# The last part of an output product: weights packed in two tiles, results in three banks

### What is the reference?

```python
mixed = jnp.concatenate([o_a, o_b, o_c, o_d], axis=-1) @ w_out[l]   # 1024 x 1024
x = x + gt_a * mixed
h = rmsnorm(x, norm_ffn_g[l]) * (1.0 + sc_m) + sh_m
u = h @ w_up                                                        # conv_ffn
gate, val = jnp.split(u, 2, axis=-1)
```

### What was edited?

The last two slices of all eight tiles are loaded into two ring slots, four to a slot, as two full tiles `("mixedb", 0)` and `("mixedb", 1)`, each split by one instruction per engine, two tiles ahead, that is during the last two tiles of "mixed". The eight results go to banks 2, 0, 1 in turn. The splits of gate2 0 and val2 0 stand between the eight results, and the split of gate2 1 moves from ahead of the norm's factor into `write_h`.

```diff
-            out += PROJ + BESIDE + [("mixedb", o) for o in range(KT)]
+            out += PROJ + BESIDE + [("mixedb", h) for h in range(2)]
...
-PART = {"mixed": (0, 6), "mixedb": (6, KT)}
+MIXED_BANK = [2, 0, 1, 2, 0, 1, 2, 0]
+PART = {"mixed": (0, 6)}
...  TensorE
+    def mixed_rest(o):
+        name, b = ("mixedb", o // 4), MIXED_BANK[o]
+        n, bank = N[name], m.acc[b][:, :]
+        s, r = n % SPLIT, PLACE[name] % RING
+        e.wait_ge(*c.at("lo", n))
+        e.wait_ge(*c.at("acc_free", *state["acc"][b]))
+        state["acc"][b] = "mixedb", o
+        for j in range(2):
+            if o == 0:
+                mixed_ready(6 + j)
+            hi, lo = m.WH[:, s, 2 * (o % 4) + j, :], m.WL[:, r, 2 * (o % 4) + j, :]
+            e.matmul(bank, hi, m.O2BH[:, j, :], start=j == 0, stop=False)
+            e.matmul(bank, hi, m.O2BL[:, j, :], start=False, stop=False)
+            mm = e.matmul(bank, lo, m.O2BH[:, j, :], start=False, stop=j == 1)
+        mm.then_inc(*c.up("chunk_done", ("rest_done", o), *([("done", n)] if o % 4 == 3 else [])))
+
     for o in range(KT):
-        whole(chunk(("mixedb", o), m.O2BH, m.O2BL, k0=-6, ks=[6, 7], ready=mixed_ready if o == 0 else None))
+        mixed_rest(o)
...  ScalarE, write_h
+            if k == 2 and stage == "ffn2":
+                split_hi(N["gate2", 1])
...  ScalarE
     for o in range(KT):
-        whole(chunk(("mixedb", o), lambda o=o: square_mixed(o), nk=2))
-    split_hi(N["gate2", 1])
+        if o in (0, 4):
+            split_hi(N["mixedb", o // 4] + AHEAD)
+        square_mixed(o)
...  VectorE, write_h
+            if k == 4 and stage == "ffn2":
+                split_lo(N["gate2", 1])
...  VectorE
     def mixed_out(o):
+        e.wait_ge(*c.at("rest_done", o))
         e.wait_ge(*c.at("x_part", o))
-        e.scalar_tensor_tensor(m.xT[:, o, :], bank_of("mixedb", o), ...
+        e.scalar_tensor_tensor(m.xT[:, o, :], m.acc[MIXED_BANK[o]][:, :], ...
     for o in range(KT):
-        whole(chunk(("mixedb", o), lambda: mixed_out(o), nk=2))
-    split_lo(N["gate2", 1])
+        if o in (2, 5):
+            split_lo(N["mixedb", o // 4] + AHEAD)
+        mixed_out(o)
...  SyncE
+        if name[0] == "mixedb":
+            for i in range(4):
+                e.dma_start(m.WR[:, r, 2 * i:2 * i + 2, :], m.d["weights"][TILE["mixed", 4 * name[1] + i]][:, 6:KT, :]).then_inc(
+                    *c.up(f"landed{r}", *([("landed", place)] if i == 3 else []), by=16))
+            return
```

More of the change, by code:

```diff
@@ L89 @@
 BESIDE = ([("mixed", o) for o in range(3)] + [("phi", j) for j in range(4)] + [("mixed", o) for o in range(3, KT)])
-TILE.update({("mixedb", o): TILE["mixed", o] for o in range(KT)})
-PART = {"mixed": (0, 6), "mixedb": (6, KT)}
+MIXED_BANK = [2, 0, 1, 2, 0, 1, 2, 0]
+PART = {"mixed": (0, 6)}
 Q_TILE = {"diff": 0, "fox": 4, "stick": 8, "slc": 12, "win": 12}
@@ L2040, in mixed_out @@
     def mixed_out(o):
+        e.wait_ge(*c.at("rest_done", o))
         e.wait_ge(*c.at("x_part", o))
-        e.scalar_tensor_tensor(m.xT[:, o, :], bank_of("mixedb", o), m.MOD[:, 2 * KT + o:2 * KT + o + 1], m.xT[:, o, :],
+        e.scalar_tensor_tensor(m.xT[:, o, :], m.acc[MIXED_BANK[o]][:, :], m.MOD[:, 2 * KT + o:2 * KT + o + 1], m.xT[:, o, :],
                                ALU.mult, ALU.add).then_inc(*c.up("x_new", ("x", 5, o), ("acc_free", "mixedb", o)))
     for o in range(KT):
-        whole(chunk(("mixedb", o), lambda: mixed_out(o), nk=2))
-    split_lo(N["gate2", 1])
+        if o in (2, 5):
+            split_lo(N["mixedb", o // 4] + AHEAD)
+        mixed_out(o)
     e.wait_ge(*c.at("rb", "ffn2"))
```

### Where does the old version spend its time?

One profiled execution on the slowest core, in us unless ns is written; L12 is line 12 of the kernel. 1 busy time (PEld: TensorE's weight loads), 2 busy tenths in 40 slices (PEclk: granted clock), 3 DMA queues, 4 the chain that ended last, 5 costly groups with the idle time before them and its releaser, 6 DMA issues. The chain is left out here.

```text
span 2606.1 us, 29111 instructions
## 1 busy us (share of the span) xinstructions
PE 2496.9 (96%) x11057; PEld 1911.0 (73%) x11057; DVE 1389.4 (53%) x2469; ACT 926.5 (36%) x1583; POOL 164.3 (6%) x127
## 2 busy tenths in 40 slices
PE   8999999999999999999998999998888988799999
PEld 6666788868888776667887788886555555588887
DVE  4666555455544466665554555445654464655532
ACT  3344322342222223443223322323555453433321
POOL 0010000101110000100001111100000000100000
PEclk9999999999999999999999999999899898899999
DMA  4222233323334322122333233343212120233332
GB/s 145 66 65 59 80 117 118 111 77 120 121 113 134 125 65 73 58 65 88 117 120 97 90 120 121 105 138 113 69 49 70 38 62 22 90 97 97 97 112 91
DMA packets 68362, 242.15 MB, mean 93 GB/s; under 512 B 7638, under 2 KB 8918, under 8 KB 68224
## 3 DMA queue, kind: packets, MB, share of 16 engines
q1 hardware_dynamic: 66240, 234.44, 28.7%
q0 software_dynamic: 832, 3.75, 0.4%
q10 hardware_dynamic: 1152, 2.10, 0.2%
HBM read 238.12 MB, written 2.13 MB: 92 GB/s over the span
## 5 line engine op out<-in xcount | busy, mean ns | idle before, releaser
L476 PE MATMUL bank<-HH,WH 128*128 128x512 f32 x2088 | 874.2, 419 | 32.6 <-DVE HL L1393 24.6
L478 PE MATMUL bank<-HH,WL 128*128 128x512 f32 x2088 | 823.6, 394 | 0.0
L477 PE MATMUL bank<-HL,WH 128*128 128x512 f32 x2088 | 822.8, 394 | 0.0
L1367 DVE TENSOR_TENSOR WL<-WR,WH 128x1024 fp32r<-128x1024 f32 (+2 forms) x401 | 493.1, 1230 | 380.2 <-ACT WH L887 380.0
L887 ACT ACTIVATE WH<-WR 128x1024 fp32r<-128x1024 f32 (+2 forms) x401 | 415.7, 1037 | 647.1 <-PE bank L478 555.4
L476 PEld LDWEIGHTS bank<-HH,WH 128*128 128x128 f32 x2088 | 397.4, 190 | 175.0 <-issue 98.5
L477 PEld LDWEIGHTS bank<-HL,WH 128*128 128x128 f32 x2088 | 398.3, 191 | 90.0 <-issue 17.0
L478 PEld LDWEIGHTS bank<-HH,WL 128*128 128x128 f32 x2088 | 396.9, 190 | 85.7
L476 PE MATMUL bank<-FH,WH 128*128 128x512 f32 x528 | 206.6, 391 | 0.0
L478 PE MATMUL bank<-FH,WL 128*128 128x512 f32 x528 | 205.7, 390 | 0.0
L477 PE MATMUL bank<-FL,WH 128*128 128x512 f32 x528 | 205.5, 389 | 0.0
(11 more groups left out here) (288 smaller groups left out, 2754.8 us busy)
## 6 DMA issues: line engine op xcount, KB each, us to landing
WR<-in_weights SPq DMA_DIRECT2D x433, 512.0 KB, 3.6
WR<-in_weights SPq DMA_DIRECT2D x8, 384.0 KB, 3.1
xT<-in_x SPq DMA_DIRECT2D x8, 256.0 KB, 6.7
out_x<-xT ACTq DMA_DIRECT2D x8, 256.0 KB, 3.8
WINN<-bias_vectors POOLq DMA_DIRECT2D x1, 1824.0 KB, 7.3
STRIP<-bias_vectors POOLq DMA_DIRECT2D x1, 1024.0 KB, 8.7
WR<-in_weights SPq DMA_DIRECT2D x8, 128.0 KB, 2.4
AUX<-in_aux SPq DMA_DIRECT2D x1, 768.0 KB, 9.1
```

The source lines that it names most:

```text
L476: e.matmul(bank, hi, hi_x[:, k0 + k, :], start=first and k == ks[0], stop=False)
L477: e.matmul(bank, hi, lo_x[:, k0 + k, :], start=False, stop=False)
L478: mm = e.matmul(bank, lo, hi_x[:, k0 + k, :], start=False, stop=last and k == ks[-1])
L1367: e.tensor_tensor(m.WL[:, r, k0:k1, :], m.WR[:, r, k0:k1, :], m.WH[:, s, k0:k1, :].bitcast(F32), ALU.subtract).then_inc(*c.up("split_lo", ...
```

### How fast was the old version?

| what | value |
|---|---|
| time, median of 3 | 2606.05 us |
| the profiled execution: its time, its span | 2607.89 us, 2606.1 us |
| PE, DVE, ACT, POOL busy in the span | 96%, 53%, 36%, 6% |
| mean granted clock of TensorE | 0.978 of full speed |
| window 2209 to 2229 us: PE, DVE, ACT, POOL busy | 12.48, 11.68, 6.46, 7.71 of 20 us |
| window 2229 to 2248 us: the same, and the granted clock | 10.97, 14.15, 9.47, 1.27 of 19 us; 0.64 |
| L1367, split of a weight tile's low part on DVE, mean of one | 1230 ns |
| L887, split of its high part on ACT, mean of one | 1037 ns |

### What was predicted before the run?

A serial round over three engines, not TensorE, was taken to bound the changed stretch. The norm's chain gains 10.3 us, the moved split takes 0.3 us off: 2606.05 - 10 = 2596 us, range 2593.0 to 2599.5.

### Faster or slower?

The kernel needs nearly the same time, 0.39% less.

| | before | after |
|---|---|---|
| time, median | 2605.92 us (6 runs) | 2595.99 us (6 runs, 2594.17 to 2596.93) |
| ratio to before | | 0.9961, 95% interval 0.9948 to 0.9974 |
| the profiled execution: its time, its span | 2607.89, 2606.1 us | 2595.73, 2593.9 us |
| PE, DVE, ACT, POOL busy | 96, 53, 36, 6% | 96, 53, 36, 6% |
| mean granted clock of TensorE | 0.978 | 0.980 |

A forecast was written before the change was run, and what follows sets the result against it.

The forecast's parts named there:

- The serial round over three engines: Small tiles ahead of the norm: each waits on square, high part, low part and next addition to x, 3.4 us a tile.
- six splits less: In the round of the small tiles: the change takes six of eight splits out, the two packed ones moving into the attention.
- The low part of a quarter tile takes 1.30 us: VectorE's split in the round: takes 1.30 us, as it only ends with GpSimd's addition started just before it.
- The third bank lets TensorE start about 1 us sooner: First small tile: with three banks TensorE need not wait for the first pass's last addition, about 1 us.
- GpSimd's additions and VectorE's two splits keep up nearly: During the eight tiles: VectorE's additions and two splits of 1.2 to 1.5 us, 9 us; GpSimd's seven additions, also 9 us.
- The norm's chain: The two pairs of norm matmuls behind the tiles: end at about 2227 against 2237.3 us before, 10.3 us gained.
- The split moved into the writing of h: Split of gate2 1: costs VectorE 1.23 us there, mostly bridged by TensorE's three interleaved tiles; 0.3 us taken off.
- The way to slower: GpSimd's back-to-back additions hold up VectorE's splits, round stays 3.4 us a tile: 2608.3 us; slower by over 0.2%: chance 0.03.

### Why was the prediction right, and where a step of it was not?

The forecast was 2596.0 us; the kernel takes 2595.99 us against 2605.92 us, a ratio of 0.9961 (0.9948 to 0.9974).

The main cause is the order in which ScalarE and VectorE did their work. Before, ScalarE squared the new x of one tile and only then made the high part of the weights for a later tile; VectorE needed that high part for the low part, and made the low part ahead of its next addition to x, whose square came next. So these steps ran one behind the other, and each tile took 3.0 us or more while TensorE needed 1.36. With the high part alone moved ahead of the square, and small tiles, two banks and the number of splits left as they were, the kernel took 2596.62 us (0.9966), and the stretch from the last addition of the first pass to the first matmul on h fell from 32.71 to 23.34 us; the whole change brings it to 22.29 us. Packing the weights takes six of the round's eight splits away and makes the high part of the two that are left well ahead of their low part; no run shows what each of the two would bring alone.

Point by point:

- The serial round over three engines as the bound of this stretch: right. Its 3.4 us a tile is an average: the small tiles took 3.02 us each, and the last two, behind full splits, 3.8. The forecast put the gain down to six splits less; the run with the high part moved ahead has all eight of them and still gains 9.4 of the 10.4 us of the stretch, so what they cost lay mostly in their place in the order, not in their number.
- The low part of a quarter tile takes 1.30 us because it ends with GpSimd's addition: right. With GpSimd's additions cut to 8 of 512 columns it took 0.42 us and the kernel before 2601.78 us. The Trainium skill says, on its page "SBUF — State Buffer", section "Who interferes with whom", that a VectorE instruction with two inputs in SBUF contends with a GpSimd instruction that reads SBUF. The traces agree: the split, with two such inputs, is held up, and the addition to x, with only one besides its bank, stays at 0.75 us while GpSimd adds, as at 2213.68 us in the changed kernel.
- The third bank lets TensorE start about 1 us sooner: the start is right, 1.05 us, its worth is not. This is the step that missed. The changed kernel with two banks took 2595.16 us, no different from 2595.99 us by the spread of the runs, and its stretch was 0.62 us shorter in the trace. With three banks TensorE ends its tiles sooner but then stands idle 3.84 us until GpSimd is done, its granted clock is at 0.50, that is 1.2 GHz, and the norm's four matmuls take 3.76 us from first start to end. With two banks it is idle 1.80 us, the clock stays at 1.00, 2.4 GHz, and they take 1.95 us. In these two traces the gain at the start is given back at the end. The Trainium skill, page "TensorE: Matmul & The Clock Gate", section "What's actually happening", describes these two levels, the lower one after idleness; the traces agree with both.
- GpSimd's additions and VectorE's two splits keep up nearly: right in the sum, off in the terms. The splits took 1.84 and 2.26 us where 1.2 to 1.5 was put, and the seven additions ran from 2209.74 to 2221.41, 11.7 us and not 9. Each holds up the other: with GpSimd's additions in the changed kernel cut to 8 of 512 columns, the splits took 1.22 and 1.23 us, and the kernel 2592.69 us. The norm's chain was put at 10.3 us sooner; in the traces it ends 10.4 us sooner within the stretch.
- The split moved into the writing of h, put at 0.3 us: nothing. With it put back ahead of the norm's factor the kernel took 2595.90 us and the stretch 22.32 us.
- The way to slower, that the round stays at 3.4 us: it did not happen. GpSimd's additions did hold up the two full splits, but TensorE's eight tiles do not wait for those and follow each other at 1.36 us.

That the sum fits to 0.01 us is luck: the two medians rest on runs that spread by 2.8 and 3.9 us, and small misses of either sign cancelled.

### What carries over to other kernels?

Where several engines each do little but every step waits, write down the program order of each engine and look for a circle: an instruction for a later tile that stands behind the last step of the present one. Moving that one instruction ahead was worth 9.8 us here (2606.40 to 2596.62), about as much as repacking the weights (9.9 us). A wait named in the profile (6.8 us for banks) need not be the cause; with three banks alone the kernel took 2604.47 us (ratio 0.9985 to 1.0004), and 1.3 us of the 32.7 us stretch went.

### What did the runs show of the hardware that was not expected?

- Ending earlier can be worth nothing: behind 3.84 us of idle time the norm's four matmuls ran at a granted clock of 0.50 and took 3.76 us; behind 1.80 us, with two banks, they ran at 1.00 and took 1.95 us, and starting them later cost nothing. The idle time right ahead does not decide alone: in the kernel before with GpSimd's additions cut to 8 columns, the norm's first pair ran at 1.00 behind 2.95 us of idle time (1.10 us), and its second pair at 0.50 behind another 2.11 us (2.07 us).
- GpSimd and VectorE hold each other up in both directions: a quarter split that takes 0.42 us with GpSimd's additions cut took 1.30 us behind a full one, and a GpSimd addition of 8 columns took 0.72 us instead of 0.20 behind a VectorE split.
